# Low weights ahead of high weights in three of the seven products of a gate/up unit

### Which function is being tuned?

```python
def _swiglu(h, w_gate_up, w_down):
    gu = h @ w_gate_up
    g, u = gu[..., :D_FF], gu[..., D_FF:]
    return (jax.nn.silu(g) * u) @ w_down
```

### What was edited?

In the third, fifth and seventh product (`e` = 2, 4, 6) the eight narrow matmuls run first and the eight wide ones after them. There the semaphore `highs_read` is raised after the narrow group. The copy of the high weights for the product two after such a one waits for `product` as well.

```diff
         PART_OF = ("B11", "B11", "B11", "B21", "B12", "B22", "B11")
+        LOW_FIRST = (2, 4, 6)
...
-            def part_hi(r, n, source):
+            def part_hi(r, n, source, low_before=False):
...
                     act.wait_ge(highs_read, parts(r, n - 1))
                     act.wait_ge(t_lo, parts(r, n - 1))
+                if low_before:
+                    act.wait_ge(product, parts(r, n - 1))
                 nc.scalar.activation(ring(r, 0, n), source, ACT.Copy).then_inc(t_hi, 1)
...
-                part_hi(at.r, at.first + e, slot(place(at.r, PART_OF[e], at.u)[0]))
+                part_hi(at.r, at.first + e, slot(place(at.r, PART_OF[e], at.u)[0]),
+                        low_before=e - 2 in LOW_FIRST or e == 1 and at.nth + (at.r is not None) > 0)
...
-                pe.wait_ge(t_hi, at.part(e))
-                for k in range(QK8):
-                    ins = nc.tensor.matmul(both, ring(at.r, 0, n)[:, k * P:(k + 1) * P],
...
+                def high_weights(last):
...
+                def low_weights(last):
...
+                if e in LOW_FIRST:
+                    pe.wait_ge(t_lo, at.part(e))
+                    low_weights(False).then_inc(highs_read, 1)
+                    high_weights(True).then_inc(product, 1)
+                else:
+                    pe.wait_ge(t_hi, at.part(e))
+                    high_weights(False).then_inc(highs_read, 1)
+                    pe.wait_ge(t_lo, at.part(e))
+                    low_weights(True).then_inc(product, 1)
```

More of the change, by code:

```diff
@@ L2113, in half_product @@
                 both = whole(bank_of(at, which))
-                pe.wait_ge(t_hi, at.part(e))
-                for k in range(QK8):
-                    ins = nc.tensor.matmul(both, ring(at.r, 0, n)[:, k * P:(k + 1) * P],
[L2117 to L2125, removed]
+                def high_weights(last):
+                    for k in range(QK8):
+                        ins = nc.tensor.matmul(both, ring(at.r, 0, n)[:, k * P:(k + 1) * P],
+                                               tokens[2][:, :, k * HALF:(k + 1) * HALF],
+                                               start=e < 2 and k == 0, stop=last and k == QK8 - 1, skip_group_check=True)
+                    return ins
+                def low_weights(last):
+                    for k in range(QK8):
+                        ins = nc.tensor.matmul(both[:, 0, :], ring(at.r, 1, n)[:, k * P:(k + 1) * P],
+                                               tokens[0][:, k * HALF:(k + 1) * HALF],
+                                               start=False, stop=last and k == QK8 - 1, skip_group_check=True)
+                    return ins
+                if e in LOW_FIRST:
[7 more added lines that the diff above has]
+                    low_weights(True).then_inc(product, 1)
             def unit(at):
```

### What does the profiler show before the change?

The page is one execution under the profiler, slowest core; times in us unless marked ns, Lnnn a source line. Parts: engine busy times, 40 slices in busy tenths (PEclk is TensorE's granted clock), DMA queues, the critical chain, the costliest instruction groups (busy, mean ns, idle before and its releaser), DMA issues.

```text
span 1734.8 us, 24491 instructions
## 1 busy us (share of the span) xinstructions
PE 1716.5 (99%) x8868; PEld 1465.5 (84%) x8868; DVE 1202.8 (69%) x1286; ACT 783.3 (45%) x948; POOL 182.9 (11%) x279
## 2 busy tenths in 40 slices
PE   8999999999999999999999999999999999999997
PEld 6888888888988888888888888888887888888886
DVE  6433323335877777777777777777779978888886
ACT  5232322233344544455454545445455544445454
POOL 3000000000001111111111111111100100000043
PEclk9999999999999999999999999999999999999999
DMA  7333323252347777777777777777778886876854
GB/s 235 90 95 78 91 73 97 73 207 61 94 125 198 179 181 189 202 197 177 186 186 193 182 180 181 209 196 178 185 231 237 255 243 197 249 188 190 253 158 143
DMA packets 306547, 297.47 MB, mean 171 GB/s; under 512 B 9424, under 2 KB 258512, under 8 KB 300736
## 3 DMA queue, kind: packets, MB, share of 16 engines
q1 hardware_dynamic: 288848, 224.71, 42.1%
q0 software_dynamic: 15120, 65.54, 19.6%
q10 hardware_dynamic: 2528, 6.52, 1.1%
HBM read 203.72 MB, written 27.26 MB: 133 GB/s over the span
## 4 chain that ended last, share of the span: by engine, by line
PE 96%; DVE 2%; ACT 1%; issue 0%; DMA 0%; POOL 0%; DVEq 0%; POOLq 0%; ACTq 0%
PE ps L2116 30%; PE ps L2167 24%; PE ps L1892 21%; PE ps L2122 16%; PE ps L2100 2%; PE ps L2105 1%; DVE tmp L1372 1%; PE ps L2082 1%; PE ps L1905 0%; ACT oT L1012 0%; PE ps L2086 0%; DVE hT L1360 0%; DMA xres<-in_x_dram 0%; DVE split L1353 0%; PE ps L1947 0%
## 5 line engine op out<-in xcount | busy, mean ns | idle before, releaser
L1105 ACT ACTIVATE split<-raw 128x1024 fp32r<-128x1024 f32 x295 | 312.0, 1058 | 342.6 <-DVE raw L1587 113.0
L1576 DVE TENSOR_TENSOR split<-raw,split 128x1024 fp32r<-128x1024 f32 x295 | 360.5, 1223 | 139.2 <-ACT split L1105 135.1
L2167 PE MATMUL ps<-split,operand_hi 128*128 128x512 f32 x1232 | 380.7, 390 | 1.0 <-DVE operand_lo L1731 0.8
L2167 PEld LDWEIGHTS ps<-split,operand_hi 128*128 128x128 f32 x1232 | 231.2, 188 | 50.9 <-DVE operand_lo L1731 1.2
L1892 PE MATMUL ps<-hT,split 128*128 128x512 f32 (+1 forms) x1200 | 265.1, 381 | 0.9 <-DVE split L1353 0.9
L1892 PEld LDWEIGHTS ps<-hT,split 128*128 128x128 f32 x1200 | 218.3, 188 | 43.9 <-DVE split L1353 1.3
L2116 PE MATMUL ps<-hT,split 128*128 128x512 f32 x984 | 246.4, 392 | 0.0
L2167 PE MATMUL ps<-split,operand_lo 128*128 128x512 f32 x616 | 239.8, 389 | 0.0
L1205 ACT ACTIVATE split<-down_slot 128x2048 fp32r<-128x2048 f32 (+1 forms) x84 | 148.6, 1774 | 180.1 <-PE ps L2167 87.8
L2116 PEld LDWEIGHTS ps<-hT,split 128*128 128x128 f32 x984 | 177.1, 189 | 31.6
L1717 DVE TENSOR_TENSOR split<-down_slot,split 128x2048 fp32r<-128x2048 f32 (+1 forms) x84 | 177.2, 2110 | 20.8 <-ACT split L1205 17.2
(11 more groups left out here) (170 smaller groups left out, 1904.0 us busy)
## 6 DMA issues: line engine op xcount, KB each, us to landing
raw<-in_ffn_w_gate_up_dram SPq DMA_DIRECT2D x172, 512.0 KB, 4.8
raw<-raw POOLq DMA_DIRECT2D x81, 512.0 KB, 4.5
down_slot<-in_ffn_w_down_dram SPq DMA_DIRECT2D x32, 1024.0 KB, 7.0
raw<-in_fox_w_in_dram SPq DMA_DIRECT2D x24, 1024.0 KB, 5.8
a_sums<-pack SPq DMA_DIRECT2D x22, 1024.0 KB, 6.4
down_slot<-down_slot POOLq DMA_DIRECT2D x16, 1024.0 KB, 7.3
operand_raw<-a_sums SPq DMA_DIRECT2D x28, 512.0 KB, 6.4
down_slot<-in_ffn_w_down_dram SPq DMA_DIRECT2D x16, 768.0 KB, 6.0
```

Of the source, the lines that this page charges most:

```text
L1105: nc.scalar.activation(ring(r, 0, n), source, ACT.Copy).then_inc(t_hi, 1)
L1576: nc.vector.tensor_tensor(ring(r, 1, n), source, f32(ring(r, 0, n)), ALU.subtract).then_inc(t_lo, 1)
L2167: ins = nc.tensor.matmul(banks[:, tile, :], operand[e][part][:, i, tile * P:(tile + 1) * P], down_ring(dn, part_of_t, e)[:, i * BANK:(i + ...
```

### How long did it take before?

| | us |
|---|---|
| median of 3 runs (1736.07 to 1736.11) | 1736.1 |
| span of the profiled execution (its own time is not listed apart) | 1734.8 |
| TensorE matmul busy, share of the span | 1716.5 (99%) |
| VectorE busy | 1202.8 (69%) |
| ScalarE busy | 783.3 (45%) |
| ten units of the loop, 717.30 to 912.80: length | 195.5 |
| the same stretch: TensorE / VectorE / ScalarE busy | 195.50 / 148.70 / 97.97 |
| the same stretch: granted TensorE clock | 1.00 |
| one weight load of the wide group (L2116), mean | 0.189 |
| first and last weight load of the seven products in all units | 502.2 to 1303.9 |

### Did it help?

Slower: a run takes 2.1% more time than it did.

| | before | after |
|---|---|---|
| median us (lowest to highest), 5 runs each | 1736.1 (1736.07 to 1737.01) | 1772.23 (1772.19 to 1773.31) |
| span of the profiled execution, us | 1734.8 | 1770.2 |

The kernel became slower: ratio 1.0206, 95% interval 1.0194 to 1.0217, that is 36.1 us.

A forecast was written before the change was run, and what follows sets the result against it. TensorE was taken to bound the gate/up stage, 41 units of 19.55 us. Lateness of 0.8 to 1.0 us per unit, 33 to 41 us, less 2 to 4 us for switches, gave 1772 us, between 1762 and 1780.

The forecast's parts named there:

- the others: Fifth and seventh products in each gate/up unit: low weights ready just in time, 0 to 0.1 us late each.
- the saved switches: TensorE, gate/up units: about six fewer wide/narrow switches per unit, some 15 ns each; 2 to 4 us gained in all.
- the term for the third product: Third product's start in each gate/up unit: low weights 0.75 us late, 0.8 with the semaphore.
- The strongest objection: ScalarE/VectorE chain to the third product could run ahead on hidden slack, leaving only saved switches: 1732 us; no separate chance given.

### Why was the prediction right?

The prediction was 1772 us, between 1762 and 1780; measured were 1772.23 us.

**The main cause.** The third product now wants its low weights at its start and not 1.73 us later, and they are not there: in each of the 41 units TensorE stands for about 0.9 us in front of its narrow group until VectorE's subtraction is done. A unit takes 20.43 us against 19.55; times 41, that is the measured 36.1 us. With the third product alone in the old order the kernel took 1739.7 us beside 1736.9 before; with the third product alone in the new order it took 1770.9. That it is the lateness and not the order was shown by taking the lateness away: with most of the sum that feeds the third product's weights left out (8 of 1024 columns added) and ScalarE's copy of the first product's bank moved behind the copy of those weights, all three products in the new order took 1736.1 us beside 1736.6 before.

**The size of the wait.** The prediction read it off the trace before: low weights done at 801.95, product started at 801.20, 0.75 us or 0.8 with the semaphore; with small shares of the others, 0.8 to 1.0 us per unit. Measured in the trace after, the third product alone is 0.75 to 1.10 us late, 0.96 on average and 39.3 us in all. The whole change costs 36.1 us, which leaves some 3 us for the saved switches. So the term for the third product was a little small and the others a little large, and they made up for each other. The prediction's own terms give 1765 to 1775 us, with 1770 in the middle; that 1772 was met to a quarter of a microsecond is luck.

**Why the wait comes back in each unit.** The prediction held that the subtraction hangs on TensorE itself, through the sixth product's reading of its high weights and eight steps on ScalarE and VectorE, so that a late product makes the next one late. This was right: the chain took 10.30 us after the change and 10.28 before, while TensorE arrives after 9.42. The strongest objection, that the chain has slack and would run ahead, did not come true; a chain that ends later than the engine's own work between its two ends cannot catch up.

**The fifth and seventh product.** The prediction gave them 0 to 0.1 us each, because their copies now wait for the whole product two before and their low weights would be ready just in time. That is how it came: in the unit looked at the fifth product's were done at 820.09 for a group that started at 820.14, the seventh's at 825.66 for 825.71, and both groups start 1.06 us after the group before, the normal distance. With only these two products in the new order the kernel lost 2.8 us, by another cause: three packing steps on VectorE in every second unit put the fifth product's low weights 0.36 or 0.16 us off, and there its copy had no added wait. In the full change the steps start 0.58 us after the third product does (815.17 after 814.59) and not 1.68 us after it (843.15 after 841.47), since that product is itself late, and VectorE is done in time. The prediction did not name them. The added waits alone, with all wide groups first, took 1736.9 us beside 1736.9.

**The switches.** The prediction allowed 15 ns for a saved switch between wide and narrow groups, 4 us at most in all. A unit with four fewer switches and no lateness took 19.50 us (821.97 to 841.47, the third product's start in two units of the kernel with the third product in the old order) against 19.55, 12 ns a switch; the units beside it, with the fifth product's low weights late, took 19.64 and 19.84. In the time of the kernel with the short sum and the moved copy (1736.1 us beside 1736.6) the saving was not to be told from none.

**What the prediction did not see.** It named one chain. A second one, 0.5 us shorter per unit (21.1 us in 41 units), stood behind it: ScalarE copies the first product's bank before it copies the third product's high weights. With the sum alone shortened the kernel still took 1751.9 us, 15.0 us over the time before; only with that copy moved behind did the rest go. (That copy moved with the sum left whole was not tried.) For the time of the change this made no difference, for a cure it makes all.

### What carries over to other kernels?

When two halves of an operand are made one after the other, the order in which they are used is also a deadline: before swapping it, set the time at which each half is ready beside the time at which it would be wanted, in the trace of the kernel before. If the making of the late half hangs, over some steps, on the same engine's earlier work, count both ways round from that common point: the difference is lost once per round, and it does not wear off. And before shortening the chain, look for the next one behind it, in each engine's order of instructions.

### What did the runs show of the hardware?

The pace of the weight loads depends on what stands beside them. Eight narrow ones (256 columns) take 1.06 us behind wide ones and 0.96 behind narrow ones, eight wide ones (512 columns) 1.73 behind narrow ones and 1.81 behind wide ones, so that mixing and sorting come to almost the same (2.79 against 2.77 us per product). Within a group the wide ones come every 216 to 226 ns, the narrow ones every 120 to 134. The Trainium skill, "TensorE: Matmul & The Clock Gate", section "Back-to-back issue gap", gives columns / 2.4 GHz + 2.5 ns at full clock as the gap of isolated matmuls (216 ns for 512 columns; an estimate by it for 256 is 109 ns), and about 131 ns per matmul for a sustained stream of pairs of load and matmul at 512 columns. The groups here are such pairs; the wide ones lie at or above the isolated gap and far from 131 ns, the narrow ones above 109 ns, and the measurement decides. A pause of 0.9 us in every 20.4 left the granted clock at 1.00.
